# Expert weights of a mixture-of-experts layer in whole-row units through a ring of 20 slots, with gate_up ordered by k

## What was changed

The 20 MiB of the five weight tensors become a ring of 20 slots of 1 MiB. A unit is 128 rows of one expert's weights with all their columns: for gate_up one k (rows of 8 KB), for down two neighbouring rows in one partition (8 KB again), so that the contraction rows of down are numbered otherwise and the activations are transposed with a stride of two to match. The units are loaded in the order in which they are used. Gate_up now holds four banks open and goes k by k, for the first six k; for the last two it goes chunk by chunk, so that the chunks finish one after the other. Its bias comes first, with 32 rows of partitions for each chunk in place of a picker of 128 rows for each. Down goes two k at a time over both chunks. The pairs are unrolled, the scatter of a pair comes after gate_up of the next, and the transposes of p move from the last pair to behind the leftover jobs.

```diff
-SPLIT = 2
-STEPS = 4
+UNITS_PER_PAIR = 24
+RING = 20
+LATE = 6
+DN_STEPS = 4
 SLOTS = 64
 PAIRS = E // 2
+N_UNITS = PAIRS * UNITS_PER_PAIR
...
+        ring = [t[:, 2048 * n:2048 * (n + 1)] for t in slot + [down_slot] for n in range(4)]
...
-        ind = mo(GU * P).rearrange("p (n s) -> p n s", n=GU)
+        ind = mo(P)
...
+        dn_runs = a["w_down"][0].rearrange("e (q p j) n -> e p q (j n)", p=P, j=2)
...
+        def ring_used(eng, u):
+            p, step = u // UNITS_PER_PAIR, u % UNITS_PER_PAIR // 2
+            if step < LATE:
+                eng.wait_ge(unit_used, (LATE + DN_STEPS - 1) * p + step + 1)
+            elif step < KT:
+                eng.wait_ge(gu_done, GU * (p + 1))
+            elif step < KT + DN_STEPS - 1:
+                eng.wait_ge(unit_used, (LATE + DN_STEPS - 1) * p + LATE + step - KT + 1)
+            else:
+                eng.wait_ge(dn_done, DN * (p + 1))
...
-            def load_gate_up(n, a0):
-                if n == SPLIT:
-                    load_quarters(a0, range(4))
-                    return
-                for half in range(2):
-                    sp.dma_start(gu_slot[n][half], gu_w[a0 + half][:, :, CHUNK * n:CHUNK * (n + 1)]).then_inc(ld_gu[n], 16)
-            def load_quarters(a0, quarters):
-                n = SPLIT
-                for q in quarters:
-                    half, k = q // 2, slice(KT // 2 * (q % 2), KT // 2 * (q % 2 + 1))
-                    sp.dma_start(gu_slot[n][half][:, k], gu_w[a0 + half][:, k, CHUNK * n:CHUNK * (n + 1)]).then_inc(ld_gu[n], 16)
-            def load_down(n, a0, to=dn_slot, done=ld_dn):
-                for half in range(2):
-                    sp.dma_start(to[half], dn_w[a0 + half][:, :, CHUNK * n:CHUNK * (n + 1)]).then_inc(done, 16)
+            def load_unit(u):
+                p, step, half = u // UNITS_PER_PAIR, u % UNITS_PER_PAIR // 2, u % 2
+                e = 2 * p + half
+                rows_of = gu_w[e][:, step] if step < KT else dn_runs[e][:, step - KT]
+                sp.dma_start(ring[u % RING], rows_of).then_inc(ld_unit[u % RING], 16)
             unit_ready(sp, "ga3")
-            load_gate_up(0, 0)
+            for u in range(0, 4):
+                load_unit(u)
             unit_ready(sp, "gb3")
-            load_gate_up(1, 0)
+            for u in range(4, 8):
+                load_unit(u)
             unit_ready(sp, "fo1")
             sp.wait_ge(ro_made, 2)
             sp.dma_start(W[3], rows(a["w_out"][0])).then_inc(ld["out"], 16)
-            load_down(0, 0)
+            for u in range(16, 20):
+                load_unit(u)
             unit_ready(sp, "pr7")
             sp.dma_start(gain_ffn, a["ffn_norm"].to_broadcast([P, D])).then_inc(ld["gain_ffn"], 16)
-            load_gate_up(2, 0)
+            for u in range(8, 12):
+                load_unit(u)
             sp.wait_ge(s_zero, 5)
             sp.dma_start(bdown[0:E, :], a["b_down"][0]).then_inc(ld["b_down"], 16)
             unit_ready(sp, "out3")
-            load_gate_up(3, 0)
-            def next_gate_up(n, p):
-                sp.wait_ge(gu_done, GU * p + (n + 1))
-                load_gate_up(n, 2 * p + 2)
-            def rest_of_down(p):
-                sp.wait_ge(dn_done, DN * p + 1)
-                load_down(1, 2 * p)
-            def next_down(p):
-                sp.wait_ge(dn_done, DN * p + 2)
-                load_down(0, 2 * p + 2)
-            with sp.Fori(0, PAIRS - 1 - STEPS) as p:
-                next_gate_up(0, p)
-                next_gate_up(1, p)
-                next_gate_up(2, p)
-                rest_of_down(p)
-                next_gate_up(3, p)
-                next_down(p)
-            last = PAIRS - 1
-            for step in range(STEPS):
-                p = last - STEPS + step
-                before = range(STEPS - 1 - step)
-                next_gate_up(0, p)
-                next_gate_up(1, p)
-                if before:
-                    sp.wait_ge(gu_done, GU * p + (SPLIT + 1))
-                    load_quarters(2 * p + 2, before)
-                rest_of_down(p)
-                sp.wait_ge(gu_done, GU * p + (SPLIT + 1))
-                load_quarters(2 * p + 2, range(len(before), 4))
-                next_gate_up(3, p)
-                next_down(p)
-            sp.wait_ge(gu_done, GU * last + 2)
+            for u in range(12, 16):
+                load_unit(u)
+            for u in range(RING, N_UNITS):
+                ring_used(sp, u - RING)
+                load_unit(u)
+            ring_used(sp, N_UNITS - RING + 3)
...
+            def pair(p):
+                def clip_chunk(n):
+                    dve.wait_ge(gu_done, GU * p + (n + 1))
+                    if GU * p + n >= 2:
+                        dve.wait_ge(sig_done, GU * p + n - 1)
+                    clip(bank[4 + n], act_chunk(n), n % 2, clipped)
+                def gate_chunk(n):
+                    dve.wait_ge(sig_done, GU * p + (n + 1))
+                    v.tensor_tensor(act_chunk(n), act_chunk(n), ex[n % 2], ALU.mult).then_inc(act_made, 1)
+                if p:
                     dve.wait_ge(ct_done, p)
                 for half in range(2):
                     s = slice(SLOTS * half, SLOTS * (half + 1))
                     ins = one_hot([comb[:, t, s] for t in range(TT)], lambda t: col(posm, t, 2 * p + half),
                                   lambda t: col(wr, t, 2 * p + half))
                 ins.then_inc(comb_made, 1)
-                if not last:
+                if p + 1 < PAIRS:
                     dve.wait_ge(gather_done, 2 * p + 2)
                     pair_hot(p + 1)
-                for n in range(GU):
-                    dve.wait_ge(gu_done, GU * p + (n + 1))
-                    if not (first and n == 0):
-                        dve.wait_ge(act_made, GU * p + n)
-                    swiglu(bank[4 + n % 2], act[:, 256 * n:256 * (n + 1)], clipped, act_made,
-                           lambda: dve.wait_ge(sig_done, GU * p + (n + 1)))
-                if not last:
+                clip_chunk(0)
+                clip_chunk(1)
+                gate_chunk(0)
+                clip_chunk(2)
+                gate_chunk(1)
+                clip_chunk(3)
+                gate_chunk(2)
+                gate_chunk(3)
+                if p + 1 < PAIRS:
                     pair_picker(p + 1)
-                if first:
-                    dve.wait_ge(acc_begun, 1)
-                save_down(p, 0)
                 dve.wait_ge(ct_done, p + 1)
-                v.tensor_copy(combT, bank[7][:, 0:T]).then_inc(ct_saved, 1)
-                if first:
-                    make_jobs()
-                save_down(p, 1)
-            def save_down(p, n):
-                dve.wait_ge(dn_done, DN * p + (n + 1))
-                v.tensor_copy(Y[:, CHUNK * n:CHUNK * (n + 1)], bank[5 + n][:, :]).then_inc(y_saved, 1)
+                v.tensor_copy(combT, bank[5][:, 0:T]).then_inc(ct_saved, 1)
+                for n in range(DN):
+                    dve.wait_ge(dn_done, DN * p + (n + 1))
+                    v.tensor_copy(Y[:, CHUNK * n:CHUNK * (n + 1)], bank[6 + n][:, :]).then_inc(y_saved, 1)
...
+            def bias(b, n, cols):
+                c32 = slice(E * n, E * (n + 1))
+                for c in cols:
+                    mm(b[c, :], ind[c32, c], bgu[c32, :], start=True, stop=False, skip_group_check=True)
...
+            def scatter_pair(p):
                 pe.wait_ge(ct_saved, p + 1)
-                pe.wait_ge(y_saved, 2 * p + 1)
-                scatter([0])
-            def finish_pair(p):
-                pe.wait_ge(y_saved, 2 * p + 2)
-                return scatter([1])
+                pe.wait_ge(y_saved, DN * (p + 1))
+                return scatter()
...
+            def gate_up_pair(p):
+                u0 = UNITS_PER_PAIR * p
+                def piece(n, k):
+                    for half, c in enumerate(AB):
+                        last = mm(bank[4 + n][c, :], xg[:, k, c], ring[(u0 + 2 * k + half) % RING][:, CHUNK * n:CHUNK * (n + 1)],
+                                  start=False, stop=(k == KT - 1), skip_group_check=True)
+                    return last
+                pe.wait_ge(ind_made, p + 1)
+                if p:
+                    pe.wait_ge(y_saved, DN * p)
                 pe.wait_ge(xg_saved, 2 * p + 2)
+                for half, c in enumerate(AB):
+                    for n in range(GU):
+                        bias(bank[4 + n], n, [c])
+                for k in range(LATE):
+                    for half in range(2):
+                        ring_landed(pe, u0 + 2 * k + half)
+                    for n in range(GU):
+                        last = piece(n, k)
+                    last.then_inc(unit_used, 1)
+                for k in range(LATE, KT):
+                    for half in range(2):
+                        ring_landed(pe, u0 + 2 * k + half)
+                for n in range(GU):
+                    for k in range(LATE, KT):
+                        last = piece(n, k)
```

(143 more changed lines are left out.)

76 lines of the change are left out of this document (19 added, 57 removed).

## The program it belongs to

```python
logits = hn @ w_router + b_router
top_val, top_idx = top_k(logits, 4); top_w = softmax(top_val)
# for each expert e, over the tokens that chose it:
gu  = xb @ w_gate_up[e] + b_gate_up[e]      # (1024 x 2048), glu and lin interleaved
glu = minimum(gu[:, ::2], 7.0); lin = clip(gu[:, 1::2], -7.0, 7.0)
act = glu * sigmoid(1.702 * glu) * (lin + 1.0)
y   = act @ w_down[e] + b_down[e]           # (1024 x 1024)
out[token] += top_w * y
```

## The kernel as it stood

| what | before |
|---|---|
| median of 3 runs | 1352.47 us |
| span of the profiled execution | 1353.0 us |
| TensorE busy | 1184.9 us (88%) |
| VectorE busy | 268.5 us (20%) |
| ScalarE busy | 123.1 us (9%) |
| DMA moved | 444.21 MB, mean 328 GB/s |
| DMA packets under 8 KB | 217168 of 217318 |
| one SwiGLU operation on 128x256, VectorE | 424 ns |
| one eviction of 128x512, ScalarE (L577) | 593 ns |
| chain that ended last, DMA of w_down | 15% |

### Its profile

One profiled execution on the slowest core, in us unless ns is written; L12 is line 12 of the kernel. 1 busy time (PEld: TensorE's weight loads), 2 busy tenths in 40 slices (PEclk: granted clock), 3 DMA queues, 4 the chain that ended last, 5 costly groups with the idle time before them and its releaser, 6 DMA issues.

```text
span 1353.0 us, 13178 instructions
## 1 busy us (share of the span) xinstructions
PE 1184.9 (88%) x5281; PEld 542.8 (40%) x5281; DVE 268.5 (20%) x712; ACT 123.1 (9%) x246; POOL 5.0 (0%) x10
## 2 busy tenths in 40 slices
PE   6999999898979797888888797979797979797987
PEld 6768885533323232323232333333333333333333
DVE  2124312314111111111111111212020202120123
ACT  1014400100101010000000000000000000000012
POOL 1000000000000000000000000000000000000000
PEclk9999999798989898989899989999898989898989
DMA  9633367499999999999999999999999999999930
GB/s 345 258 125 125 125 257 260 156 351 367 387 354 387 377 387 384 387 369 387 378 387 381 387 368 387 378 387 363 387 378 372 387 363 387 361 387 360 388 131 31
DMA packets 217318, 444.21 MB, mean 328 GB/s; under 512 B 6432, under 2 KB 8752, under 8 KB 217168
## 3 DMA queue, kind: packets, MB, share of 16 engines
q1 hardware_dynamic: 217120, 443.36, 89.4%
q10 hardware_dynamic: 144, 0.52, 0.1%
q0 software_dynamic: 32, 0.01, 0.0%
HBM read 442.83 MB, written 1.05 MB: 328 GB/s over the span
## 4 chain that ended last, share of the span: by engine, by line
PE 81%; DMA 16%; ACT 1%; issue 1%; DVE 1%; SPq 1%; DVEq 0%
PE bank L1315 33%; PE bank L1324 19%; DMA down_slot<-in_w_down 15%; PE bank L1143 10%; PE bank L1317 4%; PE bank L1342 2%; PE bank L1151 2%; PE bank L1488 2%; PE bank L1260 2%; PE bank L1336 1%; ACT gates L577 1%; PE bank L1465 1%; PE bank L1132 1%; SPq L470 1%; DMA h<-in_x 0%
## 5 line engine op out<-in xcount | busy, mean ns | idle before, releaser
L1315 PE MATMUL bank<-slot,gates 128*64 128x512 f32 x2048 | 451.0, 593 | 0.1
L1324 PE MATMUL bank<-down_slot,gates 128*64 128x512 f32 x992 | 255.3, 674 | 129.4 <-DMA down_slot<-in_w_down 117.4
L1315 PEld LDWEIGHTS bank<-slot,gates 128*64 128x64 f32 x2048 | 143.2, 137 | 288.0 <-issue 287.7
L1324 PEld LDWEIGHTS bank<-down_slot,gates 128*64 128x64 f32 x992 | 77.4, 155 | 296.3 <-issue 164.6
L1143 PE MATMUL bank<-xnT,slot 128*128 128x256 f32 x512 | 111.4, 379 | 1.3 <-DVE xnT L776 1.3
L999 DVE COPY branches<-bank 128x512 f32<-128x512 f32 x32 | 22.1, 692 | 424.0 <-PE bank L1324 410.4
L954 DVE TENSOR_SCALAR xnT<-bank 128x256 f32<-128x256 f32 x64 | 27.2, 424 | 385.7 <-PE bank L1317 385.7
L1143 PEld LDWEIGHTS bank<-xnT,slot 128*128 128x128 f32 x512 | 97.0, 190 | 15.4 <-issue 2.5
L678 ACT ACTIVATE xnT<-xnT 128x256 f32<-128x256 f32 x64 | 26.6, 416 | 774.4 <-DVE xnT L954 774.4
L1342 PE MATMUL bank<-branches,small 128*128 128x512 f32 x128 | 63.4, 618 | 9.0 <-DVE small L992 8.1
L1307 PEld LDWEIGHTS bank<-xnT,gates 128*128 128x128 f32 x512 | 60.9, 198 | 13.6 <-issue 13.6
(11 more groups left out here) (197 smaller groups left out, 476.6 us busy)
## 6 DMA issues: line engine op xcount, KB each, us to landing
slot<-in_w_gate_up SPq DMA_DIRECT2D x96, 2048.0 KB, 17.3
down_slot<-in_w_down SPq DMA_DIRECT2D x62, 2048.0 KB, 12.7
slot<-in_w_gate_up SPq DMA_DIRECT2D x64, 1024.0 KB, 14.5
slot<-in_w_merge_gate SPq DMA_DIRECT2D x2, 4096.0 KB, 13.8
slot<-in_w_in SPq DMA_DIRECT2D x3, 2048.0 KB, 15.4
slot<-in_w_in SPq DMA_DIRECT2D x1, 4096.0 KB, 24.0
slot<-in_w_branch SPq DMA_DIRECT2D x1, 4096.0 KB, 12.7
slot<-in_w_out SPq DMA_DIRECT2D x1, 4096.0 KB, 22.1
```

The lines of the kernel that those rows point to most:

```text
L1315: mm(b[c, :], stationary[:, k, c], w[half][:, k], start=(k == 0), stop=False, skip_group_check=True)
L1324: last = mm(b[c, :], actT[:, k, c], w[half][:, k], start=(k == 0), stop=(k == FT - 1), skip_group_check=True)
```

## Measured

Run time went down by 8.2%.

The changed kernel takes 1242.4 us (median of 4 runs, 1241.78 to 1242.72) beside 1353.62 us of the kernel before in the same comparison: ratio 0.9179, 95% interval 0.916 to 0.9198, or 111 us less.

What follows compares the result with a forecast made beforehand. The prediction took the expert stage as bound by the weight stream: 1352.5 us less 90 for longer runs plus 2 for the tail gave 1264, and a stream start 4 us earlier gave 1260 us, range 1230 to 1300.

Steps and rivals of the forecast that it cites:

- What bounds the stage: Expert stage: the weight stream bounds it, 60.7 us a pair, with TensorE below at 55 to 57 us.
- The rate: Expert weight stream: runs of 8 KB sustain 415 GB/s, or 60.7 us a pair, in place of 382 GB/s.
- a load with 4 KB runs: Load of w_branch at 108 us: 423 GB/s, the only clean sample of longer runs, basis for the 415 GB/s.
- The length of the stream: Weights left after about 268 us: 382 MB need 920 us in place of some 1,010, 90 us less.
- an earlier start: Start of the expert weight stream: perhaps 4 us earlier, as single units are freed sooner than chunks.
- That a TensorE faster than the stream is enough: Expert stage: TensorE at 55 to 57 us a pair keeps up with the stream's 60.7 us.
- the ring's 20 units to even out bursts: Weight slots in the expert stage: 20 units even out bursts, helping TensorE keep under 60.7 us a pair.
- TensorE's own time: TensorE in each expert pair: 55 to 57 us, with bias perhaps 1 to 2 us where it took 4.1.
- the new waits: TensorE in each pair: activations arriving in a burst and the gather's bare eviction add 2 to 3 us.
- The floor of 1240 us: TensorE's own limit: at 56 us a pair from about 290 us the end comes near 1240 us.
- The way to the other side: Gate_up k steps: 1.5 us idle in each keeps TensorE's clock at 0.50; about 1386 us; slower by over 0.5%: 0.05.
- The tail: After the last scatter: the transposes of p are added to the tail, 2 us more.

## Review

### Why the prediction held, and which of its steps did not

The main cause of the measured outcome: the expert stage is bound by the weight stream, and the stream now moves 421 GB/s without a gap where it moved 378 in the mean (both from 300 to 1150 us). Two things had to come together. Runs of 8 KB in place of 2 KB raise the rate of the busy DMA engines from 387 to 421 GB/s: with the new kernel's loads cut into 2 KB runs on the SBUF side and all else kept, the time was 1321.6 us, against 1242.4. And small units, mostly freed as soon as a k step is done, keep the engines supplied: the old kernel with 8 KB runs alone took 1327.9 us, with the stream at 25 GB/s at one point of a pair and at 102 at another. Of the 111 us, run length alone brings 24, all the rest of the change without it 30, and the other 57 appear only with both.

**What bounds the stage.** The prediction said the stream, with TensorE below it. Right: with 4.3 us more of TensorE work in each pair (bias matmuls issued four times, 57.0 us a pair) the time rose by 4 us in all, and the stream stayed at 421 GB/s.

**The rate.** The prediction took 415 GB/s, from 423 seen for 4 us in a load with 4 KB runs. Measured 421, so the term is right within 1.5%. The reason given for it is weaker than the number: held over hundreds of us, 4 KB runs give 409 GB/s, so the short sample stood above what its own run length sustains. That a discount on it came so near to the rate of 8 KB runs is in part luck.

The Trainium skill, in "DMA: Bandwidth & Descriptors", section "Measured (HBM→SBUF, 128 partitions, SWDGE, issued from GpSimd)", has 425 GB/s for 16 MB with the pair's other core idle. The 421 GB/s here, in 1 MiB transfers from SyncE queued one behind the other, agree.

**The length of the stream.** It said 90 us less for the stream and 4 more for an earlier start. Measured: the end of the stream came 106 us earlier, of which 4 are the start. The term of 90 us was too small by 12 us, about what 421 GB/s in place of the 415 taken makes on 382 MB (907 against 920 us). That the prediction began from the real mean of before, 378, and not from the 387 of its undisturbed stretches, took the old order's dips into the sum without naming them; the new kernel with 2 KB runs shows that they and the start are worth 26 us at the stream's end.

**That a TensorE faster than the stream is enough.** The prediction argued that with 55 to 57 us of TensorE under 60.7 us of stream the rate would be used. As a step this failed, although the sum came out: the old order with 8 KB runs has 56.3 us under 59.8 and still takes 64.8 us a pair. The stream must also always have a free place to write to. The change frees its units early, which the prediction counted only for the 4 us at the start, and so the 90 us that it gave to the run length came out while the run length alone brings 24. The prediction put this down to the depth of the ring ("the ring's 20 units to even out bursts"); a ring of 12 units keeps 421 GB/s (1263.3 us, the 21 us being what is loaded ahead), while a ring of 20 whose 16 units of gate_up are held until gate_up ends stops the stream for about 23 us in a pair of 83.8 (1612.5 us, one run). It is the early freeing, not the depth beyond 12 units.

**TensorE's own time.** For TensorE alone 55 to 57 us a pair was forecast; the pairs that find their weights waiting take 52.6. The bias came to 1.1 us a pair (17.9 over 16), at the lower end of the 1 to 2 given, but the new waits, put at 2 to 3 us, are 0.30 and 0.78 us: the scatter of 3.7 us and the two late k steps cover the activations. It cost the forecast nothing, as this is off the path. The floor of 1240 us, below which the prediction let TensorE's own 56 us a pair bring no time, was therefore too high; that the time ended beside it is chance.

**The way to the other side.** The prediction's strongest rival was that TensorE would idle 1.5 us in each k step and be held at its lower clock (0.50) by it, for about 1386 us. Neither came. TensorE catches up on stored units and then stands once, 6.3 us, ahead of the last two k steps; the clock falls to 0.50 in that pause and the two steps take 8.7 us in place of 7.0. A slower TensorE then finds more units stored, so that the loss is given back within the pair.

**The tail.** 2 us more were forecast for the transposes of p. Measured: 7 us less from the end of the stream to the end (56 to 49 us), a miss of 9 us, in sign too. TensorE at the start of the tail, in the kernel before and then in the kernel after:

```profile
1291.76 7.09 PE L1324 MATMUL bank<-slot,gates 128*64 128x512 f32 x32
1299.74 1.95 PE L1342 MATMUL bank<-branches,small 128*128 128x512 f32 x4 [0.89 <-DVE branches L999]
1304.48 6.74 PE L1465 MATMUL bank<-slot 128*128 128x512 f32 x8 [2.79 <-issue]
```

```profile
1184.12 3.67 PE L1323 MATMUL bank<-branches,small 128*128 128x512 f32 x8 [0.88 <-DVE branches L975]
1191.26 0.66 PE L1464 MATMUL bank<-cmain,slot 128*128 128x128 f32 x4 [3.47 <-issue]
1192.69 5.37 PE L1469 MATMUL bank<-slot 128*128 128x512 f32 x8 [0.78 <-ACT slot L555]
```

The transposes of p themselves cost 1.4 us (1191.26 to 1192.69), so that term was about right. In both kernels the last loads of the stream are those of w_ple_gate and final_norm, for the tail. Before, when they landed at 1297 us, TensorE still had the rest of a down chunk and a scatter to do, and began the tail 7.5 us later; after, its last scatter was over at 1188 us, ahead of the stream's end at 1191, and the tail's own matmuls began 1.7 us behind that. The prediction had no term for this.

The two misses, 12 us in the stream and 9 in the tail, are taken from single profiled executions (1353.0 and 1239.8 us); together they are 21 us, beside the 18 us by which the forecast of 1260 us lay above the median of 1242.4.

### What to carry to other kernels

Where a stage is bound by a weight stream with its DMA engines full, look at the run length on the SBUF side too: with rows read whole from memory, runs of 2, 4 and 8 KB in SBUF gave 387, 409 and 421 GB/s here. Then ask, for each place in a pass, which wait of the issuing engine ends when: a faster stream in an order that frees its buffers in large blocks gave only 24 of 111 us. An order that uses and frees small units as they come (k outer, over several open banks) needed no more than 12 MiB of depth here; the other 8 only helped to load ahead of the stage.

### What the runs showed of the hardware

The cost of a packet follows a straight line over 2, 4 and 8 KB, 9.2 ns and 36.9 ps a byte for one of 16 engines, and the middle one was foretold to within 1 GB/s (408 for 409). The bias matmuls of a pair, four of 32 rows and 64 columns on four row groups for each half, end within 1.12 us (16 recorded instructions), and 64 such instructions in a row take 5.46 us, while 16 recorded instructions of 128 rows take 3.65 us: the row groups do work beside each other. And a pause of 6.29 us took TensorE to 0.50 of its clock; it had it back within 4 us of starting again (736.01 to 740 us), so that the pause cost it only 1.6 us of work.
